# Moving the steps of one head's recurrence earlier between the products of a fast matrix multiplication

## The edit

No instruction is added or taken away; three orders change. TensorE: the steps come at other slots. ScalarE: `item_hi(q, 2)` of a values pair goes ahead of the silu of `qr` and its two waits. VectorE: at the end of a gates pair `item_lo(q+1, 1)` goes ahead of `lower_second` and `gate`, and the next pair's first two weight sums come right behind `gate`; in the values pair the third and fourth weight sums, `rest_lo(q, 1)` and `item_lo(q, 2)` come sooner and `first_q` later.

```diff
-                    steps = dict(zip((13, 16, 18, 20, 22, 24, 27, 30), late(e - 1)))
+                    steps = dict(zip((10, 13, 15, 17, 19, 21, 24, 27), late(e - 1)))
                     if e > 1:
-                        steps.update(zip((3, 8), keys))
+                        steps.update(zip((2, 6), keys))
                     seven_products(2 * e - 2, steps)
-                    steps = {m: L(i) for i, m in enumerate((11, 14, 24, 31, 37, 42, 47, 51))}
-                    seven_products(2 * e - 1, {**steps, 55: lambda: v_by_token(e)})
+                    steps = {m: L(i) for i, m in enumerate((10, 12, 18, 24, 30, 36, 42, 48))}
+                    seven_products(2 * e - 1, {**steps, 53: lambda: v_by_token(e)})
@@ scalar
             def values_pair(e, q):
+                item_hi(q, 2)
                 act.wait_ge(s.evac, H0 + 4 * e + 2)
                 act.wait_ge(s.q1s, q)
                 silu(qr, s.qr)
-                item_hi(q, 2)
                 act.wait_ge(s.vt_mm, e)
@@ vector, end of gates_pair
                 upper_second(q, F)
+                item_lo(q + 1, 1)
                 lower_second(q, qr)
                 gate(e)
-                item_lo(q + 1, 1)
+                weight_sum_1(q + 1)
+                weight_sum_2(q + 1)
 
             def values_pair(e, q):
                 lower_first(q - 1, qr)
-                weight_sum_1(q)
+                weight_sum_3(q)
+                item_lo(q, 2)
+                weight_sum_4(q)
                 first_q(e)
-                weight_sum_2(q)
-                item_lo(q, 2)
                 item_lo(q, 3)
                 take(e, 0)
                 widen(e, 0)
-                weight_sum_3(q)
-                weight_sum_4(q)
+                rest_lo(q, 1)
                 item_lo(q, 4)
                 take(e, 1)
                 widen(e, 1)
                 upper_first(q, v)
-                rest_lo(q, 1)
                 take(e, 2)
```

## The program it belongs to

```python
q, f_logit, i, z = jnp.split(x @ w_in, 4, axis=-1)
f = lb + (1.0 - lb) * jax.nn.sigmoid(f_logit)
k = (1.0 - lb) * jax.nn.sigmoid(-f_logit)
q = jax.nn.silu(q) * HGRN_DK ** -0.5
A = jnp.einsum('bhtd,bhsd,bhtsd->bhts', q_c, k_c, dec)
o = jnp.einsum('bhts,bhse->bhte', A, v_c) + jnp.einsum('bhtd,bhde->bhte', q_c * jnp.exp(G), S)
o = o * lax.rsqrt(jnp.mean(o * o, axis=-1, keepdims=True) + NORM_EPS) * norm_w
out = (o * jax.nn.silu(z)) @ w_o
```

## The kernel as it stood

| what | us |
|---|---|
| median of 3 runs | 2857.72 (2854.98 to 2862.09) |
| the profiled execution, its own time | 2857.72 |
| its span, first to last instruction | 2855.9 |
| TensorE matmuls busy | 2726.8 (95%) |
| VectorE busy | 1610.9 (56%) |
| ScalarE busy | 1259.6 (44%) |
| mean granted TensorE clock | 0.985 of full speed |

### One profiled run, no edit

The page is one execution under the profiler, slowest core; times in us unless marked ns, Lnnn a source line. Parts: engine busy times, 40 slices in busy tenths (PEclk is TensorE's granted clock), DMA queues, the critical chain, the costliest instruction groups (busy, mean ns, idle before and its releaser), DMA issues. The chain is left out here.

```text
span 2855.9 us, 82517 instructions
## 1 busy us (share of the span) xinstructions
PE 2726.8 (95%) x36816; PEld 2564.4 (90%) x36816; DVE 1610.9 (56%) x2703; ACT 1259.6 (44%) x1869; POOL 115.3 (4%) x92
## 2 busy tenths in 40 slices
PE   5999999999999999999989978999999999999997
PEld 5899999999998888887779968999999999999997
DVE  7334313313326788887742276777777767775224
ACT  5344323324415555555432255444554445444222
POOL 0000000000001111111000000000000000000000
PEclk8999999999999999999999989999999999999999
DMA  3333333334311111112132242222233223234323
GB/s 126 111 103 113 113 112 110 113 112 141 109 66 55 50 54 51 55 51 79 35 121 89 87 142 72 95 95 95 92 102 109 94 81 114 95 135 137 127 88 103
DMA packets 86816, 273.48 MB, mean 96 GB/s; under 512 B 16448, under 2 KB 29504, under 8 KB 65984
## 3 DMA queue, kind: packets, MB, share of 16 engines
q1 hardware_dynamic: 77248, 250.37, 26.4%
q10 hardware_dynamic: 9216, 17.83, 1.7%
HBM read 221.63 MB, written 46.54 MB: 94 GB/s over the span
## 5 line engine op out<-in xcount | busy, mean ns | idle before, releaser
L136 PE MATMUL w_pair<-a_x_hi,keep_w_hi 128*128 128x272 f32 x2016 | 427.5, 293 | 20.3 <-DVE a_x_lo L1059 19.5
L136 PE MATMUL w_pair<-a_x_lo,keep_w_hi 128*128 128x272 f32 x2016 | 418.6, 288 | 0.0
L136 PE MATMUL w_pair<-a_x_hi,keep_w_lo 128*128 128x272 f32 x2016 | 416.5, 288 | 0.0
L1045 DVE TENSOR_TENSOR keep_w_lo<-keep_raw,keep_w_hi 128x2048 fp32r<-128x2048 f32 x63 | 144.4, 2293 | 470.0 <-ACT keep_w_hi L798 470.0
L136 PEld LDWEIGHTS w_pair<-a_x_hi,keep_w_hi 128*128 128x128 f32 x2016 | 319.3, 189 | 26.7 <-issue 21.7
L136 PEld LDWEIGHTS w_pair<-a_x_lo,keep_w_hi 128*128 128x128 f32 x2016 | 317.0, 189 | 0.0
L136 PEld LDWEIGHTS w_pair<-a_x_hi,keep_w_lo 128*128 128x128 f32 x2016 | 316.9, 188 | 0.0
L136 PE MATMUL t_pair<-t_x_hi,keep_w_hi 128*128 128x272 f32 x1216 | 262.7, 298 | 27.7 <-DVE t_x_lo L2411 9.6
L136 PE MATMUL t_pair<-t_x_lo,keep_w_hi 128*128 128x272 f32 x1216 | 254.4, 291 | 0.0
L136 PE MATMUL t_pair<-t_x_hi,keep_w_lo 128*128 128x272 f32 x1216 | 253.9, 290 | 0.0
L812 ACT ACTIVATE a_stage<-w_pair 128x544 f32<-128x544 f32 x64 | 40.0, 626 | 425.1 <-PE w_pair L136 425.1
(11 more groups left out here) (448 smaller groups left out, 6121.3 us busy)
## 6 DMA issues: line engine op xcount, KB each, us to landing
keep_raw<-in_w_in SPq DMA_DIRECT2D x64, 1024.0 KB, 5.0
keep_raw<-in_hgrn_in SPq DMA_DIRECT2D x64, 1024.0 KB, 5.1
keep_raw<-in_rwkv_wo SPq DMA_DIRECT2D x16, 1024.0 KB, 5.0
keep_raw<-in_hgrn_wo SPq DMA_DIRECT2D x16, 1024.0 KB, 4.9
t_Ss<-in_hgrn_s SPq DMA_DIRECT2D x16, 512.0 KB, 7.4
out_hgrn_s<-t_Sd SPq DMA_DIRECT2D x16, 512.0 KB, 8.0
scr_r<-a_stage ACTq DMA_DIRECT2D x16, 272.0 KB, 2.2
scr_k<-a_stage ACTq DMA_DIRECT2D x16, 272.0 KB, 2.1
```

Source lines behind the costliest of these rows:

```text
L136: mm = pe.matmul(out[:, a, 0:TH], w, x[:, kt, a * TH:(a + 1) * TH], start=(kt == order[0] and n == 0), stop=(kt == order[-1] and n == 2))
L1045: dve.tensor_tensor(w_lo[b][:, :], raw[n % 2][:, :], w_hi[b][:, :].bitcast(F32), ALU.subtract).then_inc(p.raw_lo, 1)
```

## A guess before measuring

TensorE, busy for 95% of the span, was taken to bound the kernel. Per head, 3.95 us of wait plus 2.0 for the clock less 0.1 credit, times 14, gave 82 us on 2857.7: 2940 us, range 2903 to 2966.

## Timing with the edit

Slower: a run takes 3.3% more time than it did.

The changed kernel takes 2952.42 us as the median of four runs (2946.95 to 2954.88), beside 2856.72 us for the kernel before in the same session. The ratio is 1.033, with a 95% interval of 1.0309 to 1.035: slower, by about 96 us. The forecast was 2940 us, in a range of 2903 to 2966.

A forecast was written before the change was run, and what follows sets the result against it.

The forecast's parts named there:

- TensorE sets the time and at most 0.15% is to be gained: In the 28 pairs, other engines are hidden behind TensorE; removing small pauses could gain about 4 us.
- The chain to level 0: Values pair: splits, sums, cast and table load delay the silu, so level 0 waits 3.95 us, 14 times, 55.3 us.
- The clock: Behind level 0's wait, TensorE falls to half clock in nearly every values pair: 2.0 us each, 28 us.
- The credit of 0.1 us per head: TensorE's new slots remove small pauses in steps other than norm, saving an estimated 0.1 us per head.
- Moved at nothing: Later levels, product 1 and weight loads stay covered at no cost; one failed cover would cost 4 us.
- GpSimd's product: Values pair: the tensor product falls on take(e, 2) and takes at most the later levels' slack, 0.3 to 1.4 us.
- The inputs of product 1: Values pair: lower_second's sum and item_lo(q+1, 1), needed at slot 6, 2133.05, come by 2132.2.
- One of its signs: Expected in the profile after: the busy sums of ScalarE and VectorE stay as before.
- The wait without the clock: Level 0 waits but the clock does not fall: 54 us, 2912 us; chance 0.16.
- The hidden load: The silu's table load is issued ahead of the cast, or its chain comes earlier: 36 us, 2895 us; chance 0.05.
- a switch of tables that costs twice its load: ScalarE stands still another 1.28 us ahead of the silu, each wait 5.2 us: 2958 us; chance 0.03.
- The rival without a wait: The moved norm brings the chain 3.9 us forward, level 0 does not wait: 2854 us; chance 0.04.

The follow-up runs named there:

- split_last: The changed kernel with item_lo(q+1, 1) alone moved back behind gate and the two weight sums: 2888.56 us, ratio 1.0112.
- vector_end_back: The changed kernel with VectorE's end of the gates pair as in the kernel before: 2924.76 us, ratio 1.0227.
- table_early: The changed kernel with a one-column silu of a constant added ahead of item_hi(q, 2), to load the silu's table early: 2922.47 us, ratio 1.022.
- scalar_back: The changed kernel with ScalarE's order alone as before, the silu of qr ahead of item_hi(q, 2): 2951.39 us, ratio 1.0318.
- pauses: The kernel before with sample_state moved from slot 27 to 26 and the keys' product from 8 to 9: 2848.77 us, ratio 0.9973.

## Afterwards

### Why the prediction was right, and where it was off

- *TensorE sets the time and at most 0.15% is to be gained.* The first half held. The bound was low by half: two slots gave 0.27%, 8 us, since I took 0.22 us as the least price of a step's beginning. Some steps do begin at that price (level 0), others at less: in the kernel before itself the first outputs begin 0.12 us behind the matmul ahead of them (2107.32 to 2107.44).
- *The chain to level 0.* Right in each link, within 0.1 us. The silu ends 7.7 us after the start of the values pair by the prediction (2138.54 - 2130.80) and 7.8 by the trace (2181.39 - 2173.57). The wait is 3.96 us where 3.95 was forecast, 14 times, 55.5 us where 55.3 was. That it agrees to 0.01 is in part luck: the view counts idle time from the end of the last record, and by the starts, as the forecast had it, level 0 is 2181.49 - 2177.20 - 0.22 = 4.07 us late. Ln's start, 1.95 us behind `norm`, is as worked out. The undoings agree: with the split moved back, level 0 waits 0.2 us (`split_last`), with VectorE's end as before 2.74, behind cast and load (`vector_end_back`), and with the load off the path 2.53 (`table_early`). The shares don't add up: ScalarE's order moved back by itself gave nothing (`scalar_back`).
- *The clock.* The forecast of a fall in nearly every pair held, in all 14. Its size was a little low, and this is the first term that was mis-sized: 2.0 us per head were forecast. By the distance of their starts a values pair grew by 34.25 - 27.94 = 6.3 us, of which 3.96 is the wait, so the half clock costs 2.35 (2.2 if the wait is taken by the starts), together 31 to 33 us and not 28. The half clock lasted 6.8 us, of which 5.6 had matmuls.
- *The credit of 0.1 us per head.* It had the wrong sign. The gates pair grew by 0.17 us (30.56 against 30.39 by the starts). The keys' product at its new slot does take 0.28 us less, as in `pauses` (2081.28 to 2082.21 against 2104.28 to 2105.49, from the last matmul ahead to the first behind), but the first outputs (slot 10) now wait for what VectorE writes at L2524 and take 0.42 us more (2083.66 to 2084.79 against 2107.32 to 2108.03), a wait that the prediction had at nothing. With another of 1.2 us in the last pair (L1790) this makes 3.5 us against the 1.4 credited. Together with the clock's 5 it is the 10 us by which the stretch (92 us against 82) was undersized.
- *Moved at nothing.* Levels 1 to 7 do not wait but for that last one; GpSimd's product was covered. The inputs of product 1 come by 2132.6 by the prediction's own terms, not 2132.2, still ahead of 2133.05. One of its signs missed: VectorE's busy time in the stretch is not as before but 595.6 us in place of 613.9, mostly as the splits of the rests (L2304) take 0.68 us on average where they took 1.08.
- *The rivals.* The wait without the clock is out: each fall stands in the trace. The hidden load is out, and so is a switch of tables that costs twice its load: taking the load off the path took 1.4 us off the wait and not 2.6. The Trainium skill, "ScalarE: Activation LUTs", section "What ACT_TABLE_LOAD costs", adds a drain of 1.38 us to the load; here there is 0.02 us ahead of the load and 0.01 behind it, so the measurement decides against it. The rival without a wait would have needed 3.9 us and got 0.35, as forecast.

What stays open: how the same 2.7 us wait can bring the clock down in some pairs of one run and not in others. That the neighbouring work is the same in all is plain from the kernel; what else differs was not found. The Trainium skill, "TensorE: Matmul & The Clock Gate", section "HAM oscillation — how this bites in real kernels", has a wait of some 3 to 5 us in each tile bring the clock down in each; the trace agrees at 3.96 us (14 of 14). The 2.74 us of `vector_end_back`, shorter than the page's waits, did so in 10 of 14.

### What to carry to other kernels

Where one engine is busy throughout and paced by in-order neighbours, moving its steps earlier gains nothing unless it waits, and each reordering of a neighbour is to be followed to the next step that needs it: here one split put ahead of short work cost 64 us, the rest of the change being there. On ScalarE a cast put ahead of a function takes the function's table load out of its cover; and a wait of TensorE of a few microseconds is to be priced with the half clock that may follow. To find gains, look at the starts of pipelined matmuls, not at their busy time: two steps moved by one slot gave 0.27% where no view of waits showed one.

### What was not expected

- A wait of TensorE of 2.7 us in dense work was followed by half clock in ten or twelve of fourteen pairs; after the kernel before I would have put the edge above 3.2 us, as its wait of that length was not the earlier trace rows. The two lengths of it, 0.95 and 0.90 over the pair, cost 1.4 and 2.5 us in `vector_end_back`. A longer wait does not make it dearer: 5.4 us of wait cost 1.9 for the clock, 3.96 us cost 2.35.
- Two waits of 2.2 and 2.0 us, with 1.4 us of work between them, cost as much as one of 3.96.
- Taking two pauses away gave 0.66 us per gates pair, where I had read 0.29 from the same starts: 0.1 us was hidden in each of the two pauses by the 0.22 taken off them, and another 0.1 in each of the two steps, whose own matmuls went faster.
